# Moving one PSUM copy from VectorE to ScalarE, and halving a mean on TensorE, in the state-space stages of a decoder trunk kernel

## The chip, the cores and the metric

The kernel runs on the eight cores of one Trainium2 chip. The time is device microseconds of the slowest core, the median of several executions.

## What is computed

The kernel is one inference step of a hybrid decoder layer. Ahead of the output projection the layer has two head groups that read the same normalised rows `h`: a gated chunk MLP and a state-space (SSD) mixer. The two places that matter here, cut from the reference:

```python
a_u, a_v, z, xbc, dt_raw = proj[...]              # proj = h @ w_in
v = layer_norm(gelu(a_v), ln_g, ln_b)             # gated MLP, needs all of a_v
...
y = y_diag + y_off + d_skip * xs                  # SSD, chunks of 128 tokens, 32 heads in 4 groups
y = y * silu(z)
yg = y.reshape(bsz, L, 4, 512)                    # 4 groups of 512 channels
yg = yg * rsqrt(mean(yg * yg, axis=-1) + EPS)     # group norm
y = yg.reshape(bsz, L, 2048) * norm_w
```

## The kernel before, in words

The program goes through 16 stages in a fixed order. Tokens are worked in two groups, A and B, and each group has a stage "s" (`pe_ssd`, `act_ssd`, `dve_ssd`, `pool_ssd`), here called the SSD stage. It does two things side by side. One is the SSD scan over tiles of 128 tokens, in steps: step `s` is tile `i = s // 4` and channel group `q = s % 4`. Group A has 4 tiles (16 steps) with the scan, group B the same and a fifth tile of sample tokens. The other is the projection that gives `a_v`: `pe_vunit(g, b, i)` multiplies 128 tokens by a block of 512 columns with 16 matmuls into one PSUM bank. There are four column blocks `b` and five token tiles `i`, so 20 such units in each SSD stage; a unit is called v here. Steps with q = 0, 1 and 2 hold one unit, the step with q = 3 holds two, the second of which is called v4. Twenty units need a place in PSUM, and only one bank (`pe_bank(pe, 1, ...)`) is left for them: a unit can start only when the block before it was copied out to the buffer `raw`.

All engines run programs written out by hand, in order, with semaphores between them. There is no scheduler: what stands behind a waiting instruction on its engine waits too. In step `s` the orders are:

- TensorE (PE): transposes of x (L718), decay segments (L729 to L732), `Rp` (L743), the off-diagonal output (L749), the diagonal product of step s-1 (L761), unit v (L683), the state product of step s-1 (L775), the mean of step s-2 (L787), and at q = 3 the unit v4. `Rp`, the state product and the tile's C·B product share PSUM bank 6, so L743 waits for the state addition (`Stadd`) of step s-2.
- VectorE (DVE): L1832 (scaled x), two L1840 (`Lh`, decay times C·B), L1847 (`yo`), four L1885 (`out` of step s-3, called out here), four L1868 (`D` of step s-1), L1853 (copy of block v to `raw`), L1878 (`Stadd` of step s-1), at q = 3 the copy of v4, and layer-norm statistics L1857.
- ScalarE (ACT): two exponentials L1355 (`E`), L1365 (`Ep`), L1321 (`sq`, the square of y, 128x512 in f32, of step s-2), L1122 and L1125 (`rst`, the reciprocal root of step s-3), in the first step of a tile the five Gelus L1327 over the blocks of the tile before, between two table loads (L1112), and L1375 (`Sb`, the state in bf16), which waits for `Stadd`. At the start of a tile L1344 and L1348 copy the transposed B and the C·B product, and PE's first transposes of the tile wait for L1344.
- GpSimd (POOL): L2367 and L2374 (scaled x for the state, decay of the state), L2381 and L2384 (sum and gate of y), and DMA issues between them.

The mean of squares over 512 channels is TensorE's: four matmuls of a constant matrix with the four 128-column parts of the square, in f32, added up in PSUM.

Of the kernel before, what the change touches and what calls it, by code (L numbers as in the profile page):

```python
# [104 lines left out]
def emit(nc, tables, strict):  # L105
# [62 lines left out]
    c512 = sb("c512", [128, 128])  # L168
# [222 lines left out]
    def pe_bank(pe, nb, *freed):  # L391

        b = ring["n"] % nb
        ring["n"] += 1
        if b in ring["free"]:
            s, key = ring["free"][b]
            pe.wait_ge(s.h, s.of(*key))
        ring["free"][b] = (freed[0], freed[1:])
        bank_of[freed[1:]] = b
        return ps[:, b, :]  # L400
# [274 lines left out]
    def pe_vunit(pe, g, b, i, Wa, Wb):  # L675
        if g == "A":
            h, c0 = (h7, 0) if i == 4 else (hA, 5 + 128 * i)
        else:
            h, c0 = hB, 3 + 128 * i
        bk = pe_bank(pe, 1, de, "vraw", g, b, i)  # L680
        for k in range(16):
            W = Wa if k < 8 else Wb
            o = pe.matmul(bk, h[:, k, c0:c0 + 128], W[:, (k % 8) * 512:(k % 8 + 1) * 512], start=(k == 0), stop=(k == 15))  # L683
        o.then_inc(mm.h, mm.ev("v", g, b, i))

    def pe_ssd(pe, g):
# [91 lines left out]
        def mean(s):  # L778
            if skind(g, s // 4) == "s":
                return  # L780
            pe.wait_ge(aq.h, aq.of("sq", g, s))
            if s:
                pe.wait_ge(aq.h, aq.of("ln", "rst", g, s - 1))
            elif g == "A":
                pe.wait_ge(aq.h, aq.of("ln", "y7rs"))
            for b in range(4):
                o = pe.matmul(ps[:, 1, 0:128], c512[:, :], m["sq0"][:, b * 128:(b + 1) * 128], start=(b == 0), stop=(b == 3))  # L787
            o.then_inc(sx.h, sx.ev("mean", g, s))

        for s in range(nstep + 2):  # L790
# [514 lines left out]
    def act_ssd(a, g):  # L1305
        m = M[g]
        nstep = 4 * SSDT[g]
        if g == "A":
            a.wait_ge(po.h, po.of("Stf"))
            a.wait_ge(sx.h, sx.of("yo7"))  # L1310
        else:
            a.wait_ge(misc_out.h, misc_out.of("sconv"))
        ln_exp(a)
        for q in range(4):
            a.copy(Sb[:, q * 512:(q + 1) * 512], St[:, q * 512:(q + 1) * 512]).then_inc(aq.h, aq.ev("Sb", g, q))

        def sq(s):
            a.wait_ge(po.h, po.of("ysz", g, s))
            if s:
                a.wait_ge(sx.h, sx.of("mean", g, s - 1))  # L1320
            a.activation(m["sq0"][:, :], m["ysA%d" % (s % 2)][:, :], AF.Square).then_inc(aq.h, aq.ev("sq", g, s))  # L1321

        def gelus(b):
            for i in range(5):
                a.wait_ge(de.h, de.of("vraw", g, b, i))
                table(a, "gelu_and_others")
                a.activation(gv[g][:, i, b * 512:(b + 1) * 512], raw[g][:, i, :], AF.Gelu  # L1327
                             ).then_inc(ae.h, ae.ev("gv", g, b, i))

        def rst(s):  # L1330
            a.wait_ge(sx.h, sx.of("mean", g, s))
            if s >= 2:
                a.wait_ge(dq.h, dq.of("yout", g, s - 2))
            act_rs(a, m["rst%d" % (s % 2)][:, :], [(0, 128, ps[:, 1, 0:128])], 4 * EPS, "rst", g, s)

        for s in range(nstep + 3):
            i, q = s // 4, s % 4
            if s < nstep:
                if q == 0:
                    a.wait_ge(sx.h, sx.of("Bt", g, i))  # L1340
                    if i >= 2 and i < 4:
                        a.wait_ge(sx.h, sx.of("st", g, 4 * i - 5))
                    bt = BtS if i == 4 else m["Bt%d" % (i % 2)]
                    a.copy(bt[:, :], bf(ps[:, 2, 0:256])).then_inc(ae.h, ae.ev("Bt", g, i))  # L1344
                    a.wait_ge(sx.h, sx.of("cb", g, i))
                    if i:
                        a.wait_ge(dq.h, dq.of("Lh", g, 8 * i - 1))
                    a.copy(m["cb"][:, :], ps[:, 6, :]).then_inc(ae.h, ae.ev("cb", g, i))  # L1348
                for k in (2 * q, 2 * q + 1):
                    kk = 8 * i + k  # L1350
                    a.wait_ge(sx.h, sx.of("seg", g, kk))
                    if kk >= 2:
                        a.wait_ge(dq.h, dq.of("Lh", g, kk - 2))
                    ln_exp(a)
                    a.activation(m["E%d" % (kk % 2)][:, :, :].rearrange("p a b -> p (a b)"), ps[:, 3 + k % 2, :], AF.Exp  # L1355
                                 ).then_inc(ae.h, ae.ev("E", g, kk))
                    if g == "A" and kk == 0:
                        a.wait_ge(sx.h, sx.of("mean7"))
                        act_rs(a, m7["rs"][:, :, :].rearrange("p g t -> p (g t)"), [(0, 8, ps[:, 1, 0:8])], 4 * EPS, "y7rs")
                if i < 4:  # L1360
                    a.wait_ge(sx.h, sx.of("Rp", g, s))
                    if s >= 2:
                        a.wait_ge(po.h, po.of("yadd", g, s - 2))
                    ln_exp(a)
                    a.activation(m["Ep%d" % (s % 2)][:, :], ps[:, 6, :], AF.Exp).then_inc(ae.h, ae.ev("Ep", g, s))  # L1365
            if 2 <= s < 18:
                sq(s - 2)
            if 3 <= s < 19:
                rst(s - 3)
            if q == 0 and 1 <= i <= 4:  # L1370
                gelus(i - 1)
            if 1 <= s <= 12:
                a.wait_ge(de.h, de.of("Stadd", g, s - 1))
                p = (s - 1) % 4
                a.copy(Sb[:, p * 512:(p + 1) * 512], St[:, p * 512:(p + 1) * 512]).then_inc(aq.h, aq.ev("Sb", g, s + 3))  # L1375

    def act_gate(a, g):
        t = GT[g]
# [437 lines left out]
    def dve_ssd(v, g):  # L1816
# [29 lines left out]
                v.wait_ge(ae.h, ae.of("Ep", g, s))  # L1846
                v.tensor_tensor(ep[:, :], ps[:, 7, :], ep[:, :], MUL).then_inc(de.h, de.ev("yo", g, s))  # L1847

        def vraw(b, i):
            v.wait_ge(mm.h, mm.of("v", g, b, i))  # L1850
            if b:
                v.wait_ge(ae.h, ae.of("gv", g, b - 1, i))
            v.tensor_copy(raw[g][:, i, :], pb("vraw", g, b, i)).then_inc(de.h, de.ev("vraw", g, b, i))  # L1853

        def stats(b, i):
            v.wait_ge(ae.h, ae.of("gv", g, b, i))
# [33 lines left out]
        for s in range(nstep + 3):  # L1890
            i, q = s // 4, s % 4
            if s < nstep:
                front(s)
            if g == "A" and s == 1:
                dve_halo_out(v)
            if 3 <= s < 19:
                out(s - 3)
            if 1 <= s <= nstep:
                diagonal(s - 1)
            if s < 16:  # L1900
                vraw(i, q)
            if 1 <= s <= nstep:
                state(s - 1)
            if s < 16 and q == 3:
                vraw(i, 4)
            if 4 <= s < 19 and q < 3:
                for k in (2 * q, 2 * q + 1) if q < 2 else (4,):
                    stats(i - 1, k)
# [936 lines left out]
```

## Time and profile before

| | |
|---|---|
| median of 3 runs | 2492.08 us (2491.72 to 2493.51) |
| the profiled execution, its own time | 2493.61 us |
| its span on the slowest core (core 7) | 2492.1 us |
| spans of the eight cores | 2465.2 to 2492.1 us |
| SSD stage of group A | 396 to 556 us of the span |
| SSD stage of group B | 957 to 1124 us of the span |

The span runs from the first to the last instruction of the core. All rows below are of core 7. PE is TensorE's matmuls, and the granted clock is a share of 2.4 GHz.

### The profile page before, as it was taken

Reading aid. Unit: us, or ns where it says so; the run is one execution under the profiler, and the core shown is the slowest. Engines: PE = TensorE matmul, PEld = TensorE weight load, DVE = VectorE, ACT = ScalarE, POOL = GpSimd, SP = SyncE. Lnnn points to the kernel's source line nnn. Section 1 sums busy time; section 2 is a strip of 40 time slices with the busy share of each in tenths; the row PEclk is TensorE's granted clock in tenths of the full one; section 3 lists DMA queues with packets and bytes.
Section 4 is the critical chain, followed back from the end, with each engine's and each line's share of the span. In section 5 each row is a group of like instructions: output and inputs, shape, how many; then the busy total and the mean of one; then the engine's idle time right before and its main releaser. Section 6 shows DMA issues by size and latency. Waiting matters only on the chain.

```text
span 2492.1 us, 44740 instructions; the slowest of 8 cores (2465.2 to 2492.1 us)
## 1 busy us (share of the span) xinstructions
PE 2294.8 (92%) x15985; PEld 1483.0 (60%) x15985; DVE 1366.3 (55%) x2733; ACT 868.9 (35%) x1592; POOL 676.8 (27%) x753
## 2 busy tenths in 40 slices
PE   5888998889998898887999999999999999999994
PEld 4467886558445565545767545555555666446763
DVE  4668534774235734875421496888888885000113
ACT  3665643542226533553121343333333332111111
POOL 1336522550002823551100140222221210010223
PEclk8999999999999999998989999999999999999997
DMA  9785788935996975855659899766655895987996
GB/s 218 129 169 106 129 164 130 123 90 136 189 157 128 193 138 96 128 128 186 171 104 182 167 194 187 158 159 161 161 140 123 188 185 119 176 153 131 174 197 159
DMA packets 83338, 381.55 MB, mean 153 GB/s; under 512 B 9904, under 2 KB 18352, under 8 KB 58032
## 3 DMA queue, kind: packets, MB, share of 16 engines
q0 software_dynamic: 43952, 283.27, 63.8%
q1 hardware_dynamic: 34560, 78.63, 10.9%
q10 hardware_dynamic: 4608, 16.78, 1.8%
q8 instruction: 132, 2.16, 0.4%
q14 instruction: 86, 0.70, 0.1%
HBM read 576.88 MB, written 59.85 MB: 256 GB/s over the span
## 4 chain that ended last, share of the span: by engine, by line
PE 70%; DVE 11%; DMA 7%; issue 5%; ACT 4%; POOL 1%; DVEq 0%; SPq 0%; ACTq 0%; POOLq 0%
PE psum L978 23%; PE psum L922 10%; PE psum L1001 9%; PE psum L491 6%; PE psum L860 5%; PE psum L623 5%; PE psum L683 4%; DMA t_x1r<-x_A 2%; DMA t_wslot<-w_down 2%; DVE t_caccb L1655 1%; DMA x_B<-t_mo 1%; DVE t_cacc L1663 1%; PE psum L1021 1%; DVE t_mix L1885 1%; DVE t_fa L2100 1%
## 5 line engine op out<-in xcount | busy, mean ns | idle before, releaser
L978 PE MATMUL psum<-t_h,t_wslot 128*128 128x324 bf16 (+2 forms) x4224 | 695.8, 326 | 3.4 <-DVE t_fa L2111 2.7
L978 PEld LDWEIGHTS psum<-t_h,t_wslot 128*128 128x128 bf16 x4224 | 409.9, 97 | 288.8 <-issue 4.5
L1001 PE MATMUL psum<-t_actT,t_wslot 128*128 128x321 bf16 (+1 forms) x1936 | 323.8, 329 | 8.0 <-DMA t_wslot<-w_down 6.3
L1496 ACT ACTIVATE t_fa<-psum,t_cpk 128x510 f32<-128x510 f32 (+2 forms) x264 | 175.5, 671 | 416.8 <-PE psum L978 285.2
L1001 PEld LDWEIGHTS psum<-t_actT,t_wslot 128*128 128x128 bf16 x1936 | 188.3, 97 | 143.9 <-issue 12.7
L922 PE MATMUL psum<-t_mix,t_wslot 128*128 128x321 bf16 (+1 forms) x1536 | 258.3, 331 | 5.1 <-ACT t_accw L1445 3.1
L922 PEld LDWEIGHTS psum<-t_mix,t_wslot 128*128 128x128 bf16 x1536 | 151.5, 99 | 110.3 <-issue 7.7
L2167 DVE TENSOR_TENSOR t_accf<-t_accf,t_sqf 128x510 f32<-128x510 f32 (+2 forms) x32 | 23.7, 741 | 325.7 <-ACT t_sqf L1524 325.7
L2100 DVE SCALAR_TENSOR_TENSOR t_fa<-psum,t_cpk,t_fa 128x510 f32<-128x510 f32 (+2 forms) x264 | 150.3, 569 | 75.2 <-ACT t_fa L1496 74.0
L2287 POOL TENSOR_TENSOR t_cacc<-t_cacc,t_caccb 128x512 f32<-128x512 f32 (+2 forms) x88 | 117.0, 1331 | 221.0 <-DVE t_caccb L1655 120.8
L2111 DVE SCALAR_TENSOR_TENSOR t_fa<-psum,t_cpk,t_fa 128x510 f32<-128x510 f32 (+2 forms) x264 | 150.3, 569 | 19.0 <-DVE t_fa L2100 0.9
L2277 POOL DMA_DIRECT2D t_wslot<-w_up x62 | 34.8, 561 | 426.0 <-PE psum L978 385.0
L1655 DVE SCALAR_TENSOR_TENSOR t_cacc<-psum,t_cpk,t_cacc 128x512 f32<-128x512 f32 (+2 forms) x88 | 65.8, 747 | 126.1 <-ACT t_caccb L1183 67.7
L1520 ACT COPY t_fo<-psum 128x321 f32<-128x321 f32 (+1 forms) x48 | 23.0, 480 | 319.2 <-PE psum L1001 290.5
L491 PE MATMUL psum<-t_hL,t_wslot 128*128 128x258 bf16 (+2 forms) x896 | 133.7, 307 | 0.0
L491 PE MATMUL psum<-t_hB,t_wslot 128*128 128x322 bf16 (+1 forms) x768 | 108.8, 300 | 16.3 <-DVE t_cacc L1663 16.3
L2277 POOL DMA_DIRECT2D t_wslot<-w_down x64 | 34.1, 533 | 284.3 <-PE psum L1001 230.7
L1178 ACT ACTIVATE t_cacc<-psum,t_cpk 128x512 f32<-128x512 f32 (+2 forms) x88 | 70.9, 805 | 108.2 <-PE psum L491 99.5
L491 PEld LDWEIGHTS psum<-t_hL,t_wslot 128*128 128x128 bf16 x896 | 86.8, 99 | 35.4
L491 PEld LDWEIGHTS psum<-t_hB,t_wslot 128*128 128x128 bf16 x768 | 73.3, 97 | 52.3 <-issue 22.9
L2030 DVE TENSOR_TENSOR t_accw<-t_accw,t_sqw 128x512 f32<-128x512 f32 (+1 forms) x30 | 22.8, 760 | 127.4 <-ACT t_sqw L1445 127.3
L491 PE MATMUL psum<-t_hA,t_wslot 128*128 128x259 bf16 (+1 forms) x768 | 87.6, 275 | 1.7 <-DVE t_caccb L1655 1.6
(315 smaller groups left out, 3626.5 us busy)
## 6 DMA issues: line engine op xcount, KB each, us to landing
t_wslot<-w_up POOLq DMA_DIRECT2D x62, 1024.0 KB, 11.3
t_wslot<-w_in POOLq DMA_DIRECT2D x60, 1024.0 KB, 10.1
t_wslot<-w_down POOLq DMA_DIRECT2D x64, 704.0 KB, 8.6
t_wslot<-w_out POOLq DMA_DIRECT2D x32, 1024.0 KB, 11.5
t_wslot<-w_v POOLq DMA_DIRECT2D x16, 1024.0 KB, 10.0
t_wslot<-w_ub POOLq DMA_DIRECT2D x16, 1024.0 KB, 6.1
t_sj<-sstT POOLq DMA_DIRECT2D x32, 512.0 KB, 10.6
o_sst_s<-t_sj ACTq DMA_DIRECT2D x32, 512.0 KB, 6.5
```

The costliest lines, as they stand in the source:

```text
L491: o = pe.matmul(psf[:, r0:r0 + n], W[:, (half * 16 + k) * 128:(half * 16 + k + 1) * 128], H[g][:, k, c0:c0 + n], start=(k == 0), stop=(k = ...
L623: o = pe.matmul(bk[:, 0:n], W[:, kk * 128:(kk + 1) * 128], H[g][:, k, c0:c0 + n], start=(k == 0), stop=(k == 15))
L683: o = pe.matmul(bk, h[:, k, c0:c0 + 128], W[:, (k % 8) * 512:(k % 8 + 1) * 512], start=(k == 0), stop=(k == 15))
L860: o = pe.matmul(bk[:, 0:n], W[:, kk * 128:(kk + 1) * 128], H[g][:, k, c0:c0 + n], start=(k == 0), stop=(k == 15))
L922: o = pe.matmul(bk[:, 0:n], W[:, k * 128:(k + 1) * 128], mix[g][:, k, c0:c0 + n], start=(i == 0), stop=(i == 31))
L978: o = pe.matmul(bk[:, 0:n], W[:, kk * 128:(kk + 1) * 128], h[:, k, c0:c0 + n], start=(k == 0), stop=(k == 15))
L1001: o = pe.matmul(bk[ck][:, 0:n], W[:, k * 128:(k + 1) * 128], actT[g][:, kk, c0:c0 + n], start=(kk == 0), stop=(kk == 43))
L1496: a.activation(fa[q][z][:, o0:o0 + w], pb("fconv", g, c, z, ck)[:, 2:2 + w], AF.Identity, bias=fcw[:, ch, 3:4], scale=fcw[:, ch, 2:3]).the ...
L1655: o = v.scalar_tensor_tensor(out, src, w(3 - d), out, MUL, ADD)
L2100: v.scalar_tensor_tensor(out, bk[:, 1:1 + npr], w(1), out, MUL, ADD).then_inc(dq.h, dq.ev())
L2111: o = v.scalar_tensor_tensor(out, bk[:, 0:npr], w(0), out, MUL, ADD)
L2287: pl.tensor_tensor(cacc[u % 3][:, o:npr], cacc[u % 3][:, o:npr], caccb[g][u % 2][:, o:npr], ADD).then_inc(po.h, po.ev("conv", g, c))
```

## The change

ScalarE copies every v block out of PSUM, in place of VectorE. On VectorE a new instruction, `fold`, adds the right half of the squared step to its left half (256 columns each, f32, both in SBUF), and TensorE's mean takes two matmuls over the 256 folded columns in place of four over 512.

```diff
@@ pe_vunit
-        bk = pe_bank(pe, 1, de, "vraw", g, b, i)
+        bk = pe_bank(pe, 1, ae, "vraw", g, b, i)
@@ pe_ssd, mean(s)
-            pe.wait_ge(aq.h, aq.of("sq", g, s))
+            pe.wait_ge(dq.h, dq.of("fold", g, s))
...
-            for b in range(4):
-                o = pe.matmul(ps[:, 1, 0:128], c512[:, :], m["sq0"][:, b * 128:(b + 1) * 128], start=(b == 0), stop=(b == 3))
+            for b in range(2):
+                o = pe.matmul(ps[:, 1, 0:128], c512[:, :], m["sq0"][:, b * 128:(b + 1) * 128], start=(b == 0), stop=(b == 1))
@@ act_ssd
+        def vraw(b, i):
+            a.wait_ge(mm.h, mm.of("v", g, b, i))
+            if b:
+                a.wait_ge(ae.h, ae.of("gv", g, b - 1, i))
+            a.copy(raw[g][:, i, :], pb("vraw", g, b, i)).then_inc(ae.h, ae.ev("vraw", g, b, i))
...
             if q == 0 and 1 <= i <= 4:
                 gelus(i - 1)
+            if s < 16:
+                vraw(i, q)
             if 1 <= s <= 12:
...
+            if s < 16 and q == 3:
+                vraw(i, 4)
@@ dve_ssd
+        def fold(s):
+
+            v.wait_ge(aq.h, aq.of("sq", g, s))
+            v.tensor_tensor(m["sq0"][:, 0:256], m["sq0"][:, 0:256], m["sq0"][:, 256:512], ADD
+                            ).then_inc(dq.h, dq.ev("fold", g, s))
...
             if s < nstep:
                 front(s)
+            if 2 <= s < 18:
+                fold(s - 2)
...
-            if s < 16:
-                vraw(i, q)
             if 1 <= s <= nstep:
                 state(s - 1)
-            if s < 16 and q == 3:
-                vraw(i, 4)
```

The next rows are VectorE's instructions in the last step of tile 1 of group A (q = 3) and the start of the next step, before. L1853 is the copy to `raw`, once for v and once for v4.

```order
L1832 TENSOR_TENSOR t_xdtp<-psum,t_sm 128x4x2x64
L1840 TENSOR_TENSOR t_Lh<-t_E,t_cb 128x512 x2
L1847 TENSOR_TENSOR t_Ep<-psum,t_Ep 128x512
L1885 SCALAR_TENSOR_TENSOR t_mix<-t_ysA,t_cpk,t_rst 128x128 x4
L1868 SCALAR_TENSOR_TENSOR t_ysA<-t_xs,t_cpk,psum 128x128 x4
L1853 COPY t_raw<-psum 128x512
L1878 TENSOR_TENSOR t_St<-t_St,psum 128x512
L1853 COPY t_raw<-psum 128x512
L1832 TENSOR_TENSOR t_xdtp<-psum,t_sm 128x4x2x64
```

And the same place in the changed kernel, whose line numbers are its own:

```order
L1842 TENSOR_TENSOR t_xdtp<-psum,t_sm 128x4x2x64
L1850 TENSOR_TENSOR t_Lh<-t_E,t_cb 128x512 x2
L1857 TENSOR_TENSOR t_Ep<-psum,t_Ep 128x512
L1862 TENSOR_TENSOR t_sq<-t_sq 128x256
L1895 SCALAR_TENSOR_TENSOR t_mix<-t_ysA,t_cpk,t_rst 128x128 x4
L1878 SCALAR_TENSOR_TENSOR t_ysA<-t_xs,t_cpk,psum 128x128 x4
L1888 TENSOR_TENSOR t_St<-t_St,psum 128x512
L1842 TENSOR_TENSOR t_xdtp<-psum,t_sm 128x4x2x64
```

Both copies are gone behind L1878 (`D`, L1868 before), and the fold (L1862) stands between `yo` and out.

On ScalarE, from the `rst` of the same step (q = 3) to the Gelus and exponentials of the next tile, before:

```order
L1125 ACTIVATE t_rst<-t_rst 128x128
L1375 CAST t_Sb<-t_St 128x512
L1344 COPY t_Bt<-psum 128x512
L1348 CAST t_cb<-psum 128x512
L1355 ACTIVATE t_E<-psum 128x512 x2
L1365 ACTIVATE t_Ep<-psum 128x512
...
L1112 ACT_TABLE_LOAD
L1327 ACTIVATE t_gv<-t_raw 128x512 x5
L1375 CAST t_Sb<-t_St 128x512
L1112 ACT_TABLE_LOAD
```

And in the changed kernel:

```order
L1125 ACTIVATE t_rst<-t_rst 128x128
L1334 COPY t_raw<-psum 128x512
L1383 CAST t_Sb<-t_St 128x512
L1334 COPY t_raw<-psum 128x512
L1350 COPY t_Bt<-psum 128x512
L1354 CAST t_cb<-psum 128x512
...
L1112 ACT_TABLE_LOAD
L1327 ACTIVATE t_gv<-t_raw 128x512 x5
L1334 COPY t_raw<-psum 128x512
L1383 CAST t_Sb<-t_St 128x512
L1112 ACT_TABLE_LOAD
```

The copy of v (L1334) now stands ahead of `Sb`, the copy of v4 between `Sb` and the transposed B, and in the first step of a tile the copy stands between the Gelus and `Sb`.

## Rows read from the trace of the kernel before

**Rows 1.** The page: each engine's busy us, share of the span, instructions

```profile
PE 2294.8 (92%) x15985; PEld 1483.0 (60%) x15985; DVE 1366.3 (55%) x2733; ACT 868.9 (35%) x1592; POOL 676.8 (27%) x753
```

**Rows 2.** Windows, A's and B's stage: length, busy us per engine, clock, DMA share, GB/s

```profile
396.00:556.00 160.00, 137.64 (x1032) 87.90 (x1032) 118.08 (x243) 76.96 (x147) 82.40 (x80) 0.96 0.70 111
957.00:1124.00 167.00, 142.57 (x1070) 88.03 (x1071) 127.82 (x255) 80.08 (x154) 87.46 (x90) 0.96 0.65 114
```

**Rows 3.** Line L1853, VectorE's copy: durations in ns, and who waited for it

```profile
L1853 DVE COPY t_raw<-psum x40: 676/684/693, 414.0 to 1108.8; 128x512 f32<-128x512 f32 x40
...
  PE psum L683: 14.9, 8
```

**Rows 4.** Waits in A's SSD stage: us in total, times, longest

```profile
PE psum L787 <- ACT t_rst L1122: 6.8, 1, 6.8
...
PE psum L743 <- DVE t_St L1878: 4.8, 6, 1.2
```

**Rows 5.** Timeline of PE in A: tile 1, its end, and v4 of tile 3

```profile
457.80 0.38 PE L743 MATMUL psum<-t_csT,t_selp 128*128 128x128 bf16 x4 [1.19 <-DVE t_St L1878]
...
465.51 0.38 PE L743 MATMUL psum<-t_csT,t_selp 128*128 128x128 bf16 x4 [0.55 <-DVE t_St L1878]
...
466.42 3.62 PE L683 MATMUL psum<-t_wslot,t_hA 128*128 128x512 bf16 x16
...
470.09 1.05 PE L787 MATMUL psum<-t_sq,t_c 128*128 128x128 f32 x8
473.31 3.61 PE L683 MATMUL psum<-t_wslot,t_h 128*128 128x512 bf16 x16 [2.17 <-DVE t_raw L1853]
...
478.02 0.38 PE L718 MATMUL psum<-t_identb,t_xs 128*128 128x128 bf16 x4 [0.65 <-ACT t_Bt L1344]
...
544.84 3.61 PE L683 MATMUL psum<-t_wslot,t_h 128*128 128x512 bf16 x16 [0.99 <-DVE t_raw L1853]
```

**Rows 6.** Timeline of DVE in the last step of that tile 1

```profile
466.74 2.95 DVE L1840 TENSOR_TENSOR t_Lh<-t_E,t_cb 128x512 bf16<-128x512 bf16 x2 [0.18 <-PE psum L761]
469.61 0.68 DVE L1847 TENSOR_TENSOR t_Ep<-psum,t_Ep 128x512 f32<-128x512 f32 x1
470.21 1.12 DVE L1885 SCALAR_TENSOR_TENSOR t_mix<-t_ysA,t_cpk,t_rst 128x128 bf16<-128x128 f32 x4
471.44 1.12 DVE L1868 SCALAR_TENSOR_TENSOR t_ysA<-t_xs,t_cpk,psum 128x128 f32<-128x128 bf16 x4
472.48 0.68 DVE L1853 COPY t_raw<-psum 128x512 f32<-128x512 f32 x1
```

**Rows 7.** Timeline of ACT in the first and second step of tile 1

```profile
446.27 2.71 ACT L1327 ACTIVATE t_gv<-t_raw 128x512 bf16<-128x512 f32 x5
449.14 0.62 ACT L1375 CAST t_Sb<-t_St 128x512 bf16<-128x512 f32 x1
...
451.07 1.08 ACT L1355 ACTIVATE t_E<-psum 128x512 bf16<-128x512 f32 x2
```

**Rows 8.** Timeline of POOL in the last step of tile 1

```profile
467.35 1.05 POOL L2367 TENSOR_TENSOR t_xdtd<-t_xdtp,t_sm 128x512 bf16<-128x512 bf16 x1
468.35 1.04 POOL L2374 TENSOR_TENSOR t_St<-t_St,t_sm 128x512 f32<-128x512 f32 x1
```

**Rows 9.** Groups by form, whole span: busy us, mean ns of one

```profile
L1365 ACT ACTIVATE t_Ep<-psum 128x512 f32<-128x512 f32 x32 | 19.1, 597 | 2.0 <-PE psum L743 1.9
...
L1610 DVE SCALAR_TENSOR_TENSOR t_hB<-t_xst,t_cpk,t_nrs 128x256 bf16<-128x256 f32 x32 | 13.3, 480 | 0.0
```

**Rows 10.** B: v4 of tiles 0 and 3 on PE, and a window around the latter

```profile
990.66 5.30 PE L683 MATMUL psum<-t_wslot,t_hB 128*128 128x512 bf16 x16 [2.16 <-DVE t_raw L1853]
...
1103.32 5.30 PE L683 MATMUL psum<-t_wslot,t_hB 128*128 128x512 bf16 x16 [2.17 <-DVE t_raw L1853]
...
1103.00:1109.00 6.00, 5.68 (x24) 2.46 (x24) 0.97 (x3) 0.07 (x1) 2.11 (x2) 0.72 0.01 3
```

**Rows 11.** Window in A, late in tile 2: the DMA share is the last but one

```profile
506.00:508.00 2.00, 2.00 (x15) 1.44 (x12) 1.90 (x7) 0.00 (x0) 0.29 (x1) 1.00 0.29 61
```

More of the change, by code:

```diff
@@ L1324, in gelus @@
             for i in range(5):
-                a.wait_ge(de.h, de.of("vraw", g, b, i))
+                a.wait_ge(ae.h, ae.of("vraw", g, b, i))
                 table(a, "gelu_and_others")
@@ L1847, in front @@
                 v.tensor_tensor(ep[:, :], ps[:, 7, :], ep[:, :], MUL).then_inc(de.h, de.ev("yo", g, s))
[L1849 to L1853, printed above, removed]
+        def fold(s):
+            v.wait_ge(aq.h, aq.of("sq", g, s))
+            v.tensor_tensor(m["sq0"][:, 0:256], m["sq0"][:, 0:256], m["sq0"][:, 256:512], ADD
+                            ).then_inc(dq.h, dq.ev("fold", g, s))
         def stats(b, i):
```

## The prediction

> **What bounds the kernel now.** I read the page first: TensorE is busy 92% of the span [rows 1], so on the whole it is the bound, and a saving counts only where TensorE does less or waits less. Then the windows of the two stages that the change touches: 160 and 167 us, with TensorE busy 137.6 and 142.6 [rows 2]. About 47 us of the two are TensorE idle. VectorE is next with 118 and 128 us busy; ScalarE has 77 and 80, so it has room for more work in total. Third, the waits: TensorE's unit v stands still for VectorE's copy 8 times, 14.9 us in all [rows 3], which is once for each v4 of the eight tiles of both stages; it waits for the state addition 6 times in A, 4.8 us, and once 6.8 us at the stage's end [rows 4]. Last, the timelines of one tile, to see what each wait hangs on.
>
> In the last step of tile 1, unit v runs 466.42 to 470.04, the mean starts at 470.09 and lasts 1.05, and v4 begins only at 473.31, after 2.17 us of idle [rows 5]. VectorE is the late one: its two `Lh` take 2.95, then come `yo`, out and `D`, and the copy starts at 472.48, though the block was finished 2.4 us earlier [rows 6]. The long `Lh` ends at 469.69, right after two POOL instructions (467.35 to 469.39, [rows 8]): VectorE and POOL hold each other up there. The earlier steps of the tile have short stalls of 1.19 and 0.55 at L743, for `Stadd`, which stands behind `D` and the copy on VectorE [rows 5].
>
> **The change part by part.**
>
> *The copy of v and the v4 stall.* ScalarE is free in that step once its `rst` is done, and can copy as soon as the block is ready. So the bank is free before v4 is wanted. What now stands ahead of v4 is the mean, and it waits for the fold, which follows `yo`. `yo` ends at 470.29 [rows 6]. The fold's cost is not in the trace. The nearest rows are instructions with two f32 inputs out of SBUF: out's four of 128 columns stream in 1.12, 0.28 each [rows 6], and one of 256 columns alone takes 480 ns [rows 9]. I take 0.4 us in the stream, between the two, and keep both as bounds. The fold ends about 470.7, the mean now takes half of 1.05, 0.5 us, and v4 can begin at 471.2 instead of 473.31: 2.1 us earlier. Where the v4 stall was 1.0 us, as in tile 3 of A [rows 5], VectorE is earlier relative to TensorE, the fold is not waited for, and the gain is the stall plus half a mean, 1.5 us. The 14.9 us over 8 stalls are six of about 2.15 and two of 1.0. Sum: 6 x 2.1 + 2 x 1.5 = **15.6 us less**.
>
> *The copy of v4, ahead of the next tile.* It stands ahead of L1344 on ScalarE, and TensorE's first transposes already wait 0.65 us for L1344 [rows 5]. An ACT instruction on 128x512 f32 from PSUM takes 597 ns [rows 9], and it begins while TensorE still does the small transposes that L1344 needs. I take 0.2 us later per tile, bounds 0 and 0.6: **1.6 us more** in eight tiles.
>
> *The copy of v behind the Gelus.* The five Gelus end at 448.98 and `Sb` starts at 449.14 [rows 7]. The copy goes between and puts `Sb` and the exponentials (451.07) back by about 0.35 (0.6 less the 0.15 of waiting there, and `Stadd` is ready). VectorE waits for these exponentials, and so does the rest of the tile. Against it VectorE's chain has lost the copy ahead of `Stadd`, 0.6 in the stream (0.68 alone, less the overlap with its neighbour) [rows 3, 6], and got the fold, 0.4. +0.35 + 0.4 - 0.6 is 0.15, once a tile in six tiles: 0.9. In the other steps the same exchange is -0.2, about three a tile: 24 x 0.2 = 4.8 less if VectorE alone set the pace. It does not: after `D` POOL has its own series of work, and VectorE's two-input instructions come out behind it, as the `Lh` did. What VectorE gains before the lock it then waits. I take **0** for this exchange, with bounds of 1 us per tile to either side, 8 us.
>
> *Half the means.* TensorE does 0.5 us less in each of 32 steps, 16 us in all; but in the second, third and fourth step of a tile it then arrives sooner at L743 and waits longer for `Stadd`, so of these 16 us only what is already in the v4 term counts. **0** beyond that.
>
> *The stage's end.* The last means run alone behind a 6.8 us wait [rows 4]; half of each is saved, up to 1 us a stage. On the other side ScalarE's copy of the last v4 stands ahead of `sq` and `rst`, and with them out and `D` of the last step, about 1.3 us in A. **0**, bounds -2 and +2.6.
>
> *The clock.* After the 2.17 us stall in B's tile 3, v4 took 5.30 us, where it takes 3.61 in A, and the granted clock of that window is 0.72 of 2.4 GHz [rows 10]: part of it ran at 1.2 GHz. So did v4 of B's tile 0, 5.30 us too. With the idle ahead of it gone both might run at full clock, 1.7 us each. But in A the same 2.17 us did no harm [rows 5], so the stall alone does not decide. I take half, **1.7 us less**, bounds 0 and 3.4.
>
> *The weights.* Tile 3 of A starts about 5 us earlier, near 508. Its blocks come in a queue that is busy until just after 506, as the share of 0.29 shows [rows 11]; their issue moves forward with the tiles, so I charge nothing. Everything behind the stages starts earlier by the same amount.
>
> Sum: -15.6 + 1.6 + 0 - 1.7 = -15.7 us. Against the profiled execution's own 2493.6 us that gives 2477.9; this execution stands 1.5 us above the median of the runs, so about **2476 us**, 0.65% faster. A measurement of this kernel tells about 0.2%, 5 us, from no change.
>
> **The rivals.**
>
> *VectorE and POOL miss each other.* With the copy gone, both `Lh` may get in ahead of POOL's two instructions, and their 2.95 us shrink toward 0.75. For it: the gap is a matter of some 0.2 us. Against it: what `Lh` doesn't wait for, the fold and out meet later. If it holds for two steps a tile at 0.5 us each, 8 us more come off: 2468 us, and 2463 with the full clock term.
>
> *The stall is handed on.* The bank is free, but ScalarE's in-order copies delay `Sb`, L1344 or the exponentials by 0.6 us each, and VectorE's loop is unchanged; then the shifts at the tile's start (0.6 x 8) and the exchange (8 us) eat nearly all: -15.6 + 4.8 + 8 = -2.8, about 2489 us.
>
> *Slower: the fold waits for POOL in every step.* The copy read PSUM; the fold reads two pieces of SBUF, as the `Lh` that ended with POOL's instruction does [rows 6, 8]. If the fold waits for one POOL instruction, 1.05 us, in the 24 steps with q = 1 to 3, and out and `D` are not simply moved behind a wait they had anyway, this costs 25 us against the 15.7: about 2501 us. It decides from 15.7 / 24 = 0.65 us per step. Against it: out, which reads two pieces of SBUF as well, followed `yo` directly in this step at its undisturbed 1.12 for four [rows 6], so mostly POOL is through by then. The Trainium skill (SBUF — State Buffer, "Who interferes with whom") states the mechanism as a rule: VectorE and GpSimd share one pair of SBUF ports as an exclusive lock. By that rule a fold that meets a POOL instruction waits for all of it and the old copy never did; the trace agrees as far as the `Lh` pair, 2.95 us with POOL beside it.
>
> **How the numbers follow.** The forecast (stalls at v4 gone, the loop otherwise much as it was, 5 to 22 us faster) has 0.72; VectorE and POOL missing each other 0.12; the stall handed on 0.10; slower through the fold 0.06. Faster is the first two, 0.84; same is the third, 0.10; slower the last, 0.06. The bounds of the terms reach from -15.6 - 8 - 3.4 - 2 = -29 us to about zero; I leave the far end of either side out and take 2466 to 2489.
>
> **What would show each step.** In the changed profile L683's waits for a copy should be gone, or below 1 us, and v4 begin straight behind the mean. The mean's row should show two matmuls and, in the q = 3 steps, a wait for the fold below 0.7 us. The stall at L743 should be longer than 1.19 and 0.55. TensorE's wait for L1344 should be some 0.8. The two stages should be 7 to 9 us shorter each. The prediction is wrong if the fold takes over 1 us on average, if VectorE's `Lh` pair falls well under its mean of now, if a wait of v for ScalarE's copy appears, or if the wait for weights opens in tile 3 of A.

## The result, and the profile after

The changed kernel takes 2485.35 us (median of 7 runs) beside 2495.04 (7 runs) for the kernel before. The ratio is 0.996, 95% interval 0.9948 to 0.9971, so the gain is about 10 us (7 to 13). Medians here and below are of all executions, while ratios and intervals leave out those in which the cores of a die were granted a lower clock, so the two can differ in the last digit. The forecast was 15.7 us of gain and 2476 us: the direction and the range hold, and the gain is about two thirds of the forecast. The rows of the kernel after are of core 1, the slowest, with a span of 2482.7 us. The kernels of the experiments have line numbers one or two off these, and their rows are of their own slowest cores. On VectorE the lines are L1862 for the fold, L1850 for `Lh`, L1857 for `yo`, L1888 for `Stadd`, L1878 for `D`, L1895 for out. ScalarE's copy is L1334, its `Bt` copy L1350. On POOL they are L2389 and L2392 on y, L2375 for `xdtd`, L2382 for its half of the state (called `Ste` below), and L2398 and L2400 for the narrowing DMA of A and of B.

The page of the kernel after, busy us by engine:

```profile
PE 2280.9 (92%) x15857; PEld 1466.7 (59%) x15857; DVE 1367.0 (55%) x2725; ACT 890.7 (36%) x1632; POOL 674.0 (27%) x753
```

Beside [rows 1] TensorE is 14 us less busy (the halved means; 16 were forecast), ScalarE 22 us more, and VectorE the same within 1 us: 40 copies are gone and 32 folds are there.

Windows over A's and B's stage, in the columns of [rows 2]:

```profile
390.00:550.00 160.00, 139.94 (x1028) 86.01 (x1026) 115.28 (x239) 86.15 (x166) 79.59 (x80) 0.95 0.74 111
950.00:1117.00 167.00, 136.95 (x1034) 81.33 (x1033) 130.45 (x257) 93.75 (x178) 87.61 (x92) 0.97 0.60 114
```

Waits of TensorE in A's stage (us in total, times, longest), which answer to [rows 4]:

```profile
PE psum L787 <- ACT t_rst L1122: 6.8, 1, 6.8
PE psum L787 <- DVE t_sq L1862: 6.7, 7, 1.4
PE psum L718 <- ACT t_Bt L1350: 5.6, 4, 2.9
PE psum L743 <- DVE t_St L1888: 3.3, 6, 0.6
```

and of the fold and of ScalarE's copy over the whole execution, which answer to [rows 3]:

```profile
L1862 DVE TENSOR_TENSOR t_sq<-t_sq x32: 407/409/659, 427.6 to 1110.4; 128x256 f32<-128x256 f32 x32
...
  PE psum L787: 19.2, 17
```

```profile
L1334 ACT COPY t_raw<-psum x40: 562/586/587, 415.9 to 1098.6; 128x512 f32<-128x512 f32 x40
```

The 14.9 us that unit v waited for a copy are gone, and nobody waits for ScalarE's copy. But the mean, which waited for nothing of VectorE, now waits 19.2 us for the fold, in 17 of its 32 places. L743 was forecast to wait longer. It waits less: 3.3 us where it was 4.8.

The steps show where the time went. The tables have times from one unit v's start to another's, in us, each the median over the eight cores, read from their timelines of TensorE. The upper one has each stage as a whole, where 7 to 9 us less were forecast. Each row of the lower one sums one kind of interval over both stages.

| v0 of tile 0 to v4 of tile 3 | before | after |
|---|---|---|
| stage A | 136.3 | 131.6 |
| stage B | 140.1 | 136.0 |

| kind of interval, 8 each (6 in the last row) | one in B's tile 1: before, after | after less before, summed |
|---|---|---|
| v0 to v1 | 7.0, 6.5 | -2.0 |
| v1 to v2 | 8.4, 9.1 | +2.8 |
| v2 to v3 | 7.6, 8.8 | +4.1 |
| v3 to v4 | 6.8, 5.5 | -11.3 |
| v4 to the next v0 | 8.8, 7.4 | -2.5 |

So v4 comes earlier, though by less than wanted. What was taken as zero was not: the second and the third interval of a tile became longer. Tiles 2 and 3 of A are the exception, and they give the first hint. A tile (v4 to v4) takes 34.5 there, but 37.2 in tile 1 of A and in all of B.

The last step of A's tile 1, first on TensorE, where [rows 5] has the mean at 470.09 and v4 at 473.31:

```profile
466.98 0.38 PE L743 MATMUL psum<-t_csT,t_selp 128*128 128x128 bf16 x4 [0.55 <-DVE t_St L1888]
...
467.95 3.62 PE L683 MATMUL psum<-t_wslot,t_hA 128*128 128x512 bf16 x16
...
472.94 0.68 PE L787 MATMUL psum<-t_sq,t_c 128*128 128x128 f32 x4 [1.15 <-DVE t_sq L1862]
473.46 3.62 PE L683 MATMUL psum<-t_wslot,t_h 128*128 128x512 bf16 x16
```

on VectorE, as in [rows 6]:

```profile
468.21 3.54 DVE L1850 TENSOR_TENSOR t_Lh<-t_E,t_cb 128x512 bf16<-128x512 bf16 x2 [0.18 <-PE psum L761]
471.68 0.68 DVE L1857 TENSOR_TENSOR t_Ep<-psum,t_Ep 128x512 f32<-128x512 f32 x1
472.28 0.41 DVE L1862 TENSOR_TENSOR t_sq<-t_sq 128x256 f32<-128x256 f32 x1
```

and on POOL, as in [rows 8] but from its work on y on:

```profile
466.38 1.27 POOL L2389 TENSOR_TENSOR t_ysA<-t_ysA,t_Ep 128x512 f32<-128x512 f32 x1 [3.64 <-DVE t_ysA L1878]
467.79 1.12 POOL L2392 TENSOR_TENSOR t_ysA<-t_ysA,t_mix 128x512 f32<-128x512 f32 x1
468.85 0.55 POOL L2398 DMA_DIRECT2D w_ub<-w_in  x1
469.41 1.05 POOL L2375 TENSOR_TENSOR t_xdtd<-t_xdtp,t_sm 128x512 bf16<-128x512 bf16 x1
470.42 1.04 POOL L2382 TENSOR_TENSOR t_St<-t_St,t_sm 128x512 f32<-128x512 f32 x1
```

The `Lh` pair takes 3.54 us where it took 2.95, and again it ends just behind POOL's last instruction (at 471.75, POOL's at 471.46). The same pair in the third step of A's tile 2, where no narrowing DMA is left to issue, VectorE and then POOL:

```profile
496.50 1.84 DVE L1850 TENSOR_TENSOR t_Lh<-t_E,t_cb 128x512 bf16<-128x512 bf16 x2
```

```profile
495.75 1.12 POOL L2392 TENSOR_TENSOR t_ysA<-t_ysA,t_mix 128x512 f32<-128x512 f32 x1
496.84 1.22 POOL L2375 TENSOR_TENSOR t_xdtd<-t_xdtp,t_sm 128x512 bf16<-128x512 bf16 x1
498.02 1.22 POOL L2382 TENSOR_TENSOR t_St<-t_St,t_sm 128x512 f32<-128x512 f32 x1
```

Without the DMA between them the pair is through after one of POOL's two instructions, not both.

### The profile page after: what moved, and what is told of

Its sections match the earlier page's. It is cut to its first block, busy times and chain, and to the rows that moved or that the text cites. A ratio compares the mean times of both kernels' runs of the same rounds, so it can differ in the third digit from the quotient of the medians.

```text
span 2482.7 us, 44548 instructions; the slowest of 8 cores (2465.1 to 2482.7 us)
## 1 busy us (share of the span) xinstructions
PE 2280.9 (92%) x15857; PEld 1466.7 (59%) x15857; DVE 1367.0 (55%) x2725; ACT 890.7 (36%) x1632; POOL 674.0 (27%) x753
## 4 chain that ended last, share of the span: by engine, by line
PE 71%; DVE 10%; issue 7%; ACT 5%; DMA 3%; POOL 1%; SPq 0%; DVEq 0%; POOLq 0%; ACTq 0%
PE psum L978 23%; PE psum L1001 12%; PE psum L922 10%; PE psum L491 7%; PE psum L860 5%; PE psum L623 5%; PE psum L683 2%; ACT L1112 1%; DMA t_xst<-xl 1%; DMA t_wslot<-w_down 1%; DVE t_caccb L1665 1%; DMA x_B<-t_mo 1%; DVE t_cacc L1673 1%; DVE t_mix L1895 1%; PE psum L1021 1%
## 5 line engine op out<-in xcount | busy, mean ns | idle before, releaser
L1850 DVE TENSOR_TENSOR t_Lh<-t_E,t_cb 128x512 bf16<-128x512 bf16 x72 | 81.4, 1166 | 31.4 <-ACT t_E L1361 25.6
```

The source lines that it names most:

```text
L1850: v.tensor_tensor(m["Lh%d" % (kk % 4)][:, :, :], m["E%d" % (kk % 2)][:, :, :], mk(m["cb"][:, q * 128:(q + 1) * 128], [(0, 4), (1, 128)]), ...
```

## The experiments

Two readings were open. P: POOL's series holds the second `Lh`, and the DMA issue in it makes the hold long. F: the fold stands on the way to the mean, and delays v4 by itself. The kernels of one table ran on one chip, beside the kernel before.

**One half of the change each.** Copy only: the mean back to four matmuls that wait for `sq`, no fold.

```diff
-            pe.wait_ge(dq.h, dq.of("fold", g, s))
+            pe.wait_ge(aq.h, aq.of("sq", g, s))
-            for b in range(2):
+            for b in range(4):
...
-            if 2 <= s < 18:
-                fold(s - 2)
```

> The copies of v are ScalarE's, as in the changed kernel, but there is no fold and the mean takes its four matmuls again. Theory P (the loss is VectorE's Lh pair, which now arrives earlier and is held up by POOL): the pair stays at 3.2 to 3.6 us in the steps with a DMA issue and the total lands near the changed kernel, 7 to 14 us below before. Theory F (the loss is the fold on the way to the mean, where TensorE waited 19 us in all): without the fold those waits go, 20 us or more below before.

Fold only: the same three places taken from the change into the kernel before.

> VectorE keeps the copies of v, and the fold and the two-matmul mean are in. Theory P: the Lh pair keeps its place against POOL, 0.75 us in the third step of a tile, the v4 stall stays at 2 us or grows by the 0.35 of the fold; total within 5 us of before, at most 8 us above it. Theory F: the fold alone costs, 8 to 15 us above before.

**The DMA issue behind POOL's two state instructions**, first in the changed kernel, then in the kernel before:

```diff
-            narrow(s)
             if s < nstep:
                 decayed(s)
+            narrow(s)
```

> The changed kernel, with POOL's narrowing DMA issue of each step moved from ahead of its two state instructions to behind them. Theory P: with no issue between them, the Lh pair goes in between POOL's instructions, about 1.9 us instead of 3.2 to 3.5, as in tiles 2 and 3 of group A where nothing is issued; a tile in group B takes 34.5 us instead of 37.3; total 8 to 18 us below the changed kernel, 18 to 28 below before. Theory F: nothing changes against the changed kernel, about 10 us below before.

> The kernel before, with the same move of POOL's DMA issue. Theory P: the long Lh pair of the last step of a tile (2.95 us) falls to 1 to 2 us and the v4 stall of 2.2 us to about 1.0, as in tiles 2 and 3 of group A; 4 to 10 us below before. Theory F says nothing of it: no difference.

| first set | median us | ratio to before | 95% interval | tiles 1 to 3 of B, us |
|---|---|---|---|---|
| before | 2497.89 | | | 38.7 38.8 36.9 |
| copy only | 2479.82 | 0.9925 | 0.9912 to 0.9937 | 35.2 35.2 35.2 |
| fold only | 2504.93 | 1.0029 | 1.0018 to 1.0040 | 39.9 39.9 38.3 |
| change, issue later | 2482.14 | 0.9931 | 0.9918 to 0.9944 | 34.6 34.5 34.5 |
| before, issue later | 2486.99 | 0.9949 | 0.9935 to 0.9963 | 35.8 35.9 35.6 |

The copy alone wins 18 us, more than the whole change; the fold alone loses 7. The first lies between P (7 to 14 below) and F (20 or more), the second near the line between them, at 8, so both readings hold a part. The DMA's place costs 37.2 - 34.5 = 2.7 us in a tile of the changed kernel, and B's stage went from 136.0 to 126.6 us. The ratio fell by less, from 0.9960 to 0.9931, some 7 us, because a new wait opened: tile 3 of A took 42.0 us. With it the kernel is 17 us below before by the ratio, where P had 18 to 28. The kernel before gained 13 us from the same move where 4 to 10 were expected; part of it is that no unit v4 ran at the lower clock in it any more (see the clock, below). Waits of TensorE in A's stage of the change with the issue later:

```profile
PE psum L702 <- DMA t_wslot<-w_v: 6.8, 1, 6.8
```

VectorE in B's tile 1 of the copy-only kernel, third and fourth step:

```profile
1036.03 1.12 DVE L1878 SCALAR_TENSOR_TENSOR t_ysA<-t_xs,t_cpk,psum 128x128 f32<-128x128 bf16 x4
...
1039.45 3.21 DVE L1850 TENSOR_TENSOR t_Lh<-t_E,t_cb 128x512 bf16<-128x512 bf16 x2
...
1044.42 1.12 DVE L1878 SCALAR_TENSOR_TENSOR t_ysA<-t_xs,t_cpk,psum 128x128 f32<-128x128 bf16 x4
...
1047.52 3.55 DVE L1850 TENSOR_TENSOR t_Lh<-t_E,t_cb 128x512 bf16<-128x512 bf16 x2 [0.18 <-PE psum L761]
...
1052.82 1.12 DVE L1878 SCALAR_TENSOR_TENSOR t_ysA<-t_xs,t_cpk,psum 128x128 f32<-128x128 bf16 x4
```

and in the same place of the kernel after:

```profile
1049.22 1.12 DVE L1878 SCALAR_TENSOR_TENSOR t_ysA<-t_xs,t_cpk,psum 128x128 f32<-128x128 bf16 x4
...
1052.32 3.54 DVE L1850 TENSOR_TENSOR t_Lh<-t_E,t_cb 128x512 bf16<-128x512 bf16 x2 [0.18 <-PE psum L761]
1055.78 0.68 DVE L1857 TENSOR_TENSOR t_Ep<-psum,t_Ep 128x512 f32<-128x512 f32 x1
1056.38 0.41 DVE L1862 TENSOR_TENSOR t_sq<-t_sq 128x256 f32<-128x256 f32 x1
1056.71 1.13 DVE L1895 SCALAR_TENSOR_TENSOR t_mix<-t_ysA,t_cpk,t_rst 128x128 bf16<-128x128 f32 x4
1057.94 1.12 DVE L1878 SCALAR_TENSOR_TENSOR t_ysA<-t_xs,t_cpk,psum 128x128 f32<-128x128 bf16 x4
```

From these rows came a third theory, the loop. `D` releases POOL. POOL runs its two instructions on y, the DMA issue and its two on the state; the second `Lh` comes out behind them. Then come `yo`, out and the next `D`. From a `D`'s start to the end of the `Lh` pair it is 1047.52 + 3.55 - 1044.42 = 6.65 with the copy alone and 1052.32 + 3.54 - 1049.22 = 6.64 after. Before, this is the last `D` ahead of [rows 6]:

```profile
463.05 1.12 DVE L1868 SCALAR_TENSOR_TENSOR t_ysA<-t_xs,t_cpk,psum 128x128 f32<-128x128 bf16 x4
```

The pair ends at 469.69, so it is 6.64 too. In that kernel the raw copy stands between `D` and `Stadd`, and this time is the same, since the copy lies beside POOL's series. From `D` to `D` it is 8.40 with the copy alone, 471.44 - 463.05 = 8.39 before, and 8.72 after: the fold's 0.33 in the stream count in full.

**The loop against two others.** Theory Q: TensorE is the bound of a step once POOL is out of the way, so the fold would win back its half mean. Theory B (a name, not the group): each 0.6 us of VectorE's work counts, and the gain of the copy is that. The DMA queue was to be relieved too, by issuing A's narrowing earlier. Copy only, then the whole change, with

```diff
-            if g == "A" and s < 8:
-                pl.dma_start(out=din["w_ub"][s, :, :], in_=din["w_in"][s, :, :]) ...
+            if g == "A":
+                for n in {0: (0, 1), 1: (2, 3), 2: (4,), 3: (5,), 4: (6,), 5: (7,)}.get(s, ()):
+                    pl.dma_start(out=din["w_ub"][n, :, :], in_=din["w_in"][n, :, :]) ...
```

and the issue behind `decayed` in both groups:

> The copies on ScalarE, no fold, POOL's DMA issue behind its two state instructions, and in group A the eight narrowing DMAs in the first six steps (two in each of the first two) in place of one in each of eight, so that the weights of tile 3 are not behind them. Loop theory (VectorE's Lh pair, yo, out and D and POOL's series from D to its second state instruction form one loop per step; work ahead of D counts in full, work behind D is hidden): with no DMA issue in the loop a step of q = 2 or 3 takes 7.3 us, a tile in B 33.5 to 34.3, and the wait for weights in A is gone; 24 to 31 us below before. Theory Q (TensorE's own work bounds the tile by now, so the loop no longer counts): B's tile stays at the 35.2 of the copy-only kernel, 17 to 21 us below before.

> The changed kernel with fold, POOL's DMA issue behind the state instructions and the early narrowing DMAs in A. Loop theory: B's tile as in the run with the later issue, 34.5 us, and the 7 us wait for weights in tile 3 of A gone: 22 to 27 us below before, and 0 to 6 us above the same kernel without fold. Theory Q: with TensorE as the bound the halved mean wins 1.8 us a tile, so this one is 5 us or more below the same kernel without fold.

Copy only, with a copy of 128x512 out of PSUM, into a buffer that nobody reads, where the raw copy stood:

```diff
+                v.tensor_copy(m["dum"][:, :], ps[:, 6, :])
```

> The copy-only kernel, and VectorE makes an additional copy of 128x512 from PSUM to an unused buffer in each step, behind D and ahead of the state addition, where its copy of v once stood. Loop theory: it is hidden beside POOL's series, and it puts the Lh pair of the third step (q = 2) back into the gap between POOL's instructions (0.75 us instead of 3.2), so the time is that of the copy-only kernel or up to 5 us below it. Theory B (each 0.6 us that VectorE is busy counts, as it is the bound of the step): 0.6 us in each of 32 steps, 10 to 19 us above the copy-only kernel.

And the changed kernel once more beside them:

> The changed kernel once more, beside the others on the same chip: 8 to 13 us below before, by every theory; 6 to 12 us above the copy-only kernel.

| second set | median us | ratio to before | 95% interval | tiles 1 to 3 of A | of B |
|---|---|---|---|---|---|
| before | 2495.40 | | | | |
| copy, later, early | 2481.80 | 0.9942 | 0.9929 to 0.9955 | 34.0 42.4 34.0 | 34.0 34.0 33.9 |
| change, later, early | 2484.71 | 0.9955 | 0.9941 to 0.9969 | 34.4 43.5 34.5 | 34.6 34.5 34.5 |
| copy only, filler | 2477.92 | 0.9928 | 0.9916 to 0.9941 | 35.2 35.1 35.4 | 35.1 35.2 35.1 |
| the change again | 2483.99 | 0.9955 | 0.9942 to 0.9967 | 37.2 34.5 34.5 | 37.3 37.3 37.3 |

With the filler the tiles take 35.1 us against 35.2 without it, and the ratio is the same. That refutes theory B, which had 10 to 19 us. With the issue out of the way the kernel with the fold has tiles of 34.5 and the one without 34.0, so the fold wins nothing where Q had it win; Q falls too. Issuing A's narrowing earlier was a miss: the wait for the weights moved from tile 3 to tile 2 and grew, and the two kernels are 14 and 11 us below before where 24 to 31 and 22 to 27 were expected. TensorE in A, tile 2, of the change with the issue later and early:

```profile
483.18 0.59 PE L702 MATMUL psum<-t_identb,t_BT 128*128 128x128 bf16 x4 [10.66 <-DMA t_wslot<-w_v]
```

The filler's trace shows how the two engines pass one another, VectorE with the `D` on either side, then POOL:

```profile
1038.41 1.12 DVE L1878 SCALAR_TENSOR_TENSOR t_ysA<-t_xs,t_cpk,psum 128x128 f32<-128x128 bf16 x4
...
1042.43 0.75 DVE L1850 TENSOR_TENSOR t_Lh<-t_E,t_cb 128x512 bf16<-128x512 bf16 x2
...
1046.13 1.12 DVE L1878 SCALAR_TENSOR_TENSOR t_ysA<-t_xs,t_cpk,psum 128x128 f32<-128x128 bf16 x4
```

```profile
1042.16 0.54 POOL L2399 DMA_DIRECT2D sstb<-sstT  x1
1042.72 1.36 POOL L2374 TENSOR_TENSOR t_xdtd<-t_xdtp,t_sm 128x512 bf16<-128x512 bf16 x1
```

This pair begins 0.27 us into the DMA issue and takes 0.75; POOL's next instruction pays, 1.36 instead of 1.05. In the copy-only kernel the same pair begins 0.6 us sooner beside the `D` ahead of it, while POOL still works on y (until 1039.83, the pair begins at 1039.45), and takes 3.21.

So the filler is hidden in the sum, not in each step. TensorE's L743 in the third and fourth step of B's tile 1, copy only:

```profile
1037.90 0.38 PE L743 MATMUL psum<-t_csT,t_selp 128*128 128x128 bf16 x4 [0.72 <-DVE t_St L1888]
...
1046.29 0.38 PE L743 MATMUL psum<-t_csT,t_selp 128*128 128x128 bf16 x4 [1.23 <-DVE t_St L1888]
```

and with the filler:

```profile
1040.87 0.38 PE L743 MATMUL psum<-t_csT,t_selp 128*128 128x128 bf16 x4 [1.33 <-DVE t_St L1889]
...
1048.59 0.38 PE L743 MATMUL psum<-t_csT,t_selp 128*128 128x128 bf16 x4 [0.53 <-DVE t_St L1889]
```

From the `D` ahead of it to the later of these it is 1.87 us with the copy alone and 2.46 with the filler: a copy ahead of `Stadd` holds up TensorE by 0.6. It is made up by the pair that slips in. The rounds from one `D` to the next in tile 2 of B, medians over the cores, show where each kernel gains and loses:

| round with the `Lh` pair of | before | copy only | copy only, filler | after |
|---|---|---|---|---|
| the second step | 8.60 | 8.74 | 8.74 | 9.08 |
| the third step | 7.72 | 8.40 | 7.72 | 8.73 |
| the fourth step | 8.40 | 8.40 | 8.39 | 8.73 |
| the next tile's first step | 12.37 | 9.72 | 10.30 | 10.72 |

The fold adds 0.33 or 0.34 to each of the first three rounds, and 1.00 to the last, which goes over TensorE: its own 0.33 there and the delay of v4. The mean waits for the fold and v4 stands behind the mean, so that after, in B's tile 1, v4 begins 0.38 us ahead of the `D` at 1057.94:

```profile
1057.04 0.68 PE L787 MATMUL psum<-t_sq,t_c 128*128 128x128 f32 x4 [1.22 <-DVE t_sq L1862]
1057.56 3.62 PE L683 MATMUL psum<-t_wslot,t_hB 128*128 128x512 bf16 x16
```

With the copy alone it begins 1.03 ahead of the `D` at 1052.82:

```profile
1051.79 3.62 PE L683 MATMUL psum<-t_wslot,t_hB 128*128 128x512 bf16 x16
```

The 0.65 us between the two is what reading F had. The loop (four times 0.33) and F (0.65) together give the 2.0 us by which a tile of B is longer with the fold (37.2 and 35.2). With the issue out of the way v4 is not delayed any more (v3 to v4 takes 4.5 with the fold, 4.6 without), and the fold costs 0.5 a tile (34.5 and 34.0).

**The issue later, and the queue.** Copy only with `narrow` behind `decayed` in B alone:

```diff
-            narrow(s)
+            if g == "A":
+                narrow(s)
             if s < nstep:
                 decayed(s)
+            if g == "B":
+                narrow(s)
```

> ScalarE's copy alone (no fold, a mean of four matmuls), with the narrowing DMA behind POOL's two state instructions in group B only; group A is as in the copy-only kernel. The loop theory (a step is one round of D, POOL's series, the second Lh, yo, out) gives B the steps that the fifth kernel showed with the same order there: tiles of 33.9 to 34.0 us where the copy-only kernel has 35.2, v0 to the last v4 about 126 instead of 129.6, and A 130 as in the copy-only kernel with its short wait for the weights, since nothing of A is moved: some 4 us below the copy-only kernel, 22 to 23 us below the kernel before, ratio 0.991. The rival says that the time won in B's steps is given back at the stage's end (the narrowing DMAs land later, or the gate behind the stage waits for something else): then B's steps are as short, and the whole is within 1 us of the copy-only kernel, ratio 0.9925.

It gave 2492.36 us beside 2510.06, ratio 0.9925 (0.9900 to 0.9951): the interval is too wide to choose, though B's tiles were 33.9 as expected. So it ran again on one chip with the copy-only kernel, and with one that has the issue later in both groups and spreads A's:

```diff
-            if g == "A" and s < 8:
-                pl.dma_start(out=din["w_ub"][s, :, :], in_=din["w_in"][s, :, :]) ...
+            if g == "A" and s in (0, 1, 2, 3, 5, 6, 8, 9):
+                w = (0, 1, 2, 3, 5, 6, 8, 9).index(s)
+                pl.dma_start(out=din["w_ub"][w, :, :], in_=din["w_in"][w, :, :]) ...
```

> The copy-only kernel once more, so that the two below have it on the same chip. B's tiles 35.2, A's v0 to the last v4 130 with a wait for the weights of 1.7 to 3 us in tile 3. Ratio 0.9925.

> Copy alone, the narrowing DMA later in group B only, on the same chip as the copy-only kernel. In its first run B's steps were as the loop theory had them (tiles 33.9) but its ratio was that of the copy-only kernel, with 5.0 us of wait for the weights in A's tile 3 where that kernel had had 2.4. If the 3.8 us won in B are kept, it is 3 to 4 us below the kernel above in this call, less what its wait in A is longer; if they are given back behind the stage, it is within 1 us of it at an equal wait in A.

> Copy alone, the narrowing DMA behind POOL's two state instructions in both groups, and group A's eight of them at steps 0 to 3, 5, 6, 8 and 9, so that six stand ahead of the last two loads of w_v and two behind. The DMA queue theory of the wait for the weights (the loads of tile 3 queue behind the narrowing, 7 to 10 us late in the fifth and sixth kernel) gives loads that land some 17 us sooner (two narrowings, 8.6 us each from the row of the queue), so no wait for the weights in A: v0 to the last v4 126 in A as in B, 4 us below the copy-only kernel in A and 4 in B, together 8 us, ratio 0.9890 to 0.9900. The rival says that the queue's total work sets the end: the loads of w_ub for the next stage, which wait for the last narrowing, come later by what A is shorter, and PE waits for them behind the stage, so that A's 4 us are given back: ratio 0.991.

| last set | median us | ratio to before | 95% interval | v0 to the last v4: A, B |
|---|---|---|---|---|
| before | 2496.75 | | | |
| copy only | 2479.56 | 0.9935 | 0.9921 to 0.9949 | 129.7, 129.4 |
| copy, issue later in B | 2476.02 | 0.9917 | 0.9903 to 0.9931 | 130.4, 125.7 |
| copy, later, A's spread | 2472.67 | 0.9905 | 0.9891 to 0.9919 | 126.9, 125.5 |

The last one is the best kernel here, 24 us below the kernel before and, by the ratios, some 13 below the change. Its stages are 2.8 and 3.9 us shorter than the copy-only kernel's, and its time is 6.9 us lower, so what the stages win is kept. Its ratio against the kernel before, 0.9905, lies between the 0.9890 to 0.9900 expected and the rival's 0.991 and does not choose between them; the distance to the copy-only kernel does, with intervals that do not overlap. Group B alone wins 3.7 in its stage and 3.5 in the median, which is as expected, though the intervals of those two overlap. POOL in A's stage of the last kernel, DMA issues:

```profile
471.83 1.14 POOL L2283 DMA_DIRECT2D t_wslot<-w_v  x2 [0.20 <-issue]
476.34 0.55 POOL L2397 DMA_DIRECT2D w_ub<-w_in  x1
484.18 0.55 POOL L2397 DMA_DIRECT2D w_ub<-w_in  x1
510.00 1.13 POOL L2283 DMA_DIRECT2D t_wslot<-w_ub  x2 [4.81 <-DMA w_ub<-w_in]
```

and TensorE there, which no longer waits for w_v:

```profile
504.98 0.39 PE L702 MATMUL psum<-t_identb,t_BT 128*128 128x128 bf16 x4
```

Two narrowings now stand behind the last loads of w_v. POOL waits 4.81 us for the last of them; what hangs on POOL then explains at most the 1.4 us by which A is still longer than B. That was not followed further.

## Why the prediction came out as it did

*v4.* The mechanism held: no wait for a copy is left. The copy alone takes v3 to v4 from 6.8 to 4.6 us in B, the whole stall. The fold gives back 0.9: with it the interval is 5.5, so 1.3 us less than before where 2.1 were forecast. The prediction let the fold end 4.3 us behind v3's start (470.7 - 466.42), taking the pair's 2.95 as given. It ended at 472.69 - 467.95 = 4.7, because the pair took 3.54, and the mean waited 1.15 and not below 0.7. Over eight tiles -11.3 was measured, where -15.6 stood: this term was 4.3 us too large. POOL's series sets the pair's end: without the copy the pair starts 0.6 us sooner behind its `D`, and ends no sooner.

*The exchange of copy for fold, taken as 0 with bounds of 8.* This step failed by size, inside its bounds: the second and the third interval grew by 2.8 and 4.1, together 6.9 us. The prediction held that POOL hides what VectorE gains behind `D`, and in the fourth step that is so: `D` to the end of the pair is 6.64 us with the copy and without. But it let the same cover hold for the fold, which stands behind the lock, between `yo` and `D`, where nothing hides it. In B the two intervals are 8.4 and 7.6 before, 8.0 and 8.3 with the copy alone, 9.0 and 8.8 with the fold on top (mean of tiles 1 to 3). So the removed copy costs 0.3 a tile there and the fold another 1.5. The 0.3 is the sum of two: `Stadd` comes 0.6 us sooner behind its `D`, but the pair of the third step also arrives 0.6 us sooner, while POOL is still at y, and falls behind the whole series; its loop is 1044.42 - 1036.03 = 8.39 us, where the filler kernel, whose pair slips in, has 1046.13 - 1038.41 = 7.72. The fold's part of a whole tile, 2.0 us, is its 0.33 in each of the four rounds and the 0.65 by which it delays v4.

*Half the means.* Taken as 0 beyond v4, which was too little; the first interval of a tile, in which nothing of VectorE is waited for, got 0.45 shorter in the six later tiles and 0.2 to 0.4 longer in the two first ones, -2.0 us. The forecast that L743 would wait longer for `Stadd` was wrong: 0.55 in both steps instead of 1.19 and 0.55, since `Stadd` no longer stands behind the copy and the mean ahead of it comes later itself.

*The copy of v4 ahead of L1344 (now L1350).* The wait went from 0.65 to 0.92, and the fifth interval, without the clock, grew by 1.7; forecast +1.6.

*The stage's end.* Forecast 0. From A's last v4 to B's first v0 it is 418.7 us before and 417.2 after (medians over the cores), and 418.3 with the copy alone; the last two means of A's stage now take 1.20 us in place of 2.04. So some 1.5 us were won there.

*The clock.* Forecast -1.7, between 0 and 3.4. In the kernel before, two units v4 in B took 5.3 us, on seven of the eight cores (one on the eighth), as in [rows 10]; after, no v4 does. The full 3.4 came back. The prediction saw no such unit in A, since core 7 has none; but on four of the eight cores v4 of A's tile 1 took 5.2 to 5.3 us as well, behind a stall of 2.2. That makes the clock's part -4.2 in the medians.

Step by step this is -11.3 + 6.9 - 2.0 + 1.7 - 4.2 = -8.9 between the first and last v of the two stages, and about -10.4 with A's end, within the 7 to 13 us of the interval. It is not closed better than that: each trace is one execution, and the time behind B's last v4 differs by 2 us between the two the other way. That the measured time fell well inside the range is in part luck. Two steps cost 11 us more than was forecast for them, and 6 us of that came back from steps that had been put at nothing or too low: the halved means, the stage's end and the clock.

Of the rivals, "VectorE and POOL miss each other" went the other way: the pair got longer (and its time with the full clock term is 2466 us by its own numbers, not 2463). "The stall is handed on" had the exchange at 8 us, near the 6.9 measured, but by another mechanism, as nothing waits for ScalarE's copies. "Slower: the fold waits for POOL in every step" named the right pair of engines at the wrong instruction. The fold's median is 409 ns and its longest 659, so it waits 0.25 us for POOL at most, and what costs is the 0.33 of every fold, the mean that waits for it, and the `Lh`. The Trainium skill (SBUF — State Buffer, "Who interferes with whom") says that whichever of the two issues first has the shared ports for its whole instruction while the other is blocked, and that issue order decides. The trace agrees where the pair is ahead of POOL's instruction (0.75 us, and POOL's next takes 1.36 in place of 1.05) and where the instructions alternate (1.84 us). It does not where a DMA issue stands between: there the second `Lh` began ahead of both of POOL's state instructions and came out behind both.

The wait for weights in tile 3 of A did not open in the changed kernel, as forecast (0.3 us on one core of eight), but it stood close behind: the copy alone gained enough to meet it (0.8 to 3.8 us, on seven cores), and the kernels with tiles of 34 us in A lost 5 to 11 us to it in tile 2 or 3, until A's narrowing was spread.

## What to carry to other kernels

Find the loop that closes over the engines (here `D`, POOL's series, `Lh`, `yo`, out, `D`) and ask of each moved instruction on which side of the lock it stands: 0.68 us of copy beside POOL's series did not lengthen a round, though `Stadd` behind it came 0.6 later; 0.33 us of fold on the lock's other side counted in every round. A saving on the busiest engine (14 us of TensorE) can end in a loss if it is bought with a new wait on the loop's way: the fold alone made the kernel 7 us slower. When a stage gets faster, look at the queue of its loads: moving other transfers behind the loads that are needed first kept the gain, moving them ahead lost it.

## What the runs showed of the hardware

- Two `Lh` instructions, each with two bf16 inputs of 128x512 out of SBUF, take 0.75 us together where they begin in POOL's DMA issue, 1.84 where they alternate with POOL's instructions (which then take 1.22 instead of 1.05), and 2.9 to 3.8 where they begin while POOL is still at y and it then issues a DMA ahead of its two on the state. The second `Lh` of such a pair by itself, in the changed kernel's trace:

```profile
431.90 2.64 DVE L1850 TENSOR_TENSOR t_Lh<-t_E,t_cb 128x512 bf16<-128x512 bf16 x1
```

  Why the DMA issue lets POOL run both before `Lh` gets in was not settled; that its place decides was shown by moving it, in the kernel before, in the changed one and in the copy-only one.
- A copy of 128x512 f32 from PSUM to SBUF takes 586 ns on ScalarE and 684 on VectorE. Adding two halves of 128x256 f32 in SBUF takes VectorE 409 ns, 0.33 in the stream.
- Two units v4 in B at half clock, 1.7 us each, vanished with the 2.2 us of idle ahead of them. In the kernel before with the issue later, where that idle is 0.4 to 1.0 us, they are gone too; in the fold-only kernel, where it is 2.1, two are there on every core. The idle alone does not decide: behind the same 2.2 us in A's tile 1 four cores lost the clock and four did not.
